# Row extrema ahead of the output scaling in VectorE's order, in a differential attention

**Profiler page.** One profiled execution on the slowest core, in us unless ns is written; L12 is line 12 of the kernel. 1 busy time (PEld: TensorE's weight loads), 2 busy tenths in 40 slices (PEclk: granted clock), 3 DMA queues, 4 the chain that ended last, 5 costly groups with the idle time before them and its releaser, 6 DMA issues.

```text
span 3365.3 us, 37736 instructions
## 1 busy us (share of the span) xinstructions
PE 2750.7 (82%) x13362; PEld 1738.2 (52%) x13362; DVE 2324.0 (69%) x4320; ACT 1250.7 (37%) x2970; POOL 971.8 (29%) x811
## 2 busy tenths in 40 slices
PE   6998899666977766868997788666796779999998
PEld 5886478333532222325583554222342557978696
DVE  4556969868898875768785467788656764567554
ACT  3222432323344432444324233333334454543353
POOL 1003324334445543444441134454344000000000
PEclk8998899888989998888999899898898899999999
DMA  8987999899999999999999799999999663676453
GB/s 300 357 319 283 379 381 415 331 392 401 416 420 427 402 417 421 389 425 386 406 364 370 287 364 399 427 427 426 384 416 405 253 229 120 244 257 218 153 200 142
DMA packets 278887, 1157.20 MB, mean 344 GB/s; under 512 B 20167, under 2 KB 21656, under 8 KB 179960
## 3 DMA queue, kind: packets, MB, share of 16 engines
q0 software_dynamic: 113408, 813.04, 58.8%
q1 hardware_dynamic: 163560, 336.07, 27.1%
q10 hardware_dynamic: 1744, 5.90, 0.4%
HBM read 1150.79 MB, written 4.13 MB: 343 GB/s over the span
## 4 chain that ended last, share of the span: by engine, by line
PE 43%; DMA 26%; DVE 15%; issue 8%; ACT 5%; POOL 1%; SPq 1%; DVEq 0%; POOLq 0%; ACTq 0%
DMA arena<-in_peer_uv,arena 19%; PE ps L1618 8%; PE ps L1115 5%; PE ps L1117 5%; PE ps L1116 5%; DVE arena L3310 4%; PE ps L1515 3%; DVE arena L3323 3%; PE ps L1323 2%; PE ps L1638 2%; PE ps L1582 2%; DMA ring<-in_w_in 1%; PE ps L1692 1%; PE ps L1219 1%; PE ps L1420 1%
## 5 line engine op out<-in xcount | busy, mean ns | idle before, releaser
L1618 PE MATMUL ps<-arena 128*128 128x512 f32 x1972 | 1063.3, 682 | 399.1 <-ACT arena L2325 378.9
L3619 POOL DMA_INDIRECT arena<-in_peer_uv,arena x732 | 905.3, 1237 | 1255.8 <-PE ps L1618 729.8
L1618 PEld LDWEIGHTS ps<-arena 128*128 128x128 f32 x1972 | 399.7, 214 | 997.4 <-ACT arena L2325 615.6
L3310 DVE CUSTOM_DVE_ANT_0 arena<-arena,hA 128x1024 f32<-128x1024 f32 x476 | 573.3, 1224 | 223.3 <-DMA arena<-in_peer_uv,arena 217.0
L2320 ACT ACTIVATE arena<-arena 128x1 f32<-128x1 f32 x768 | 155.3, 202 | 1295.1 <-DVE arena L3310 1293.8
L3310 DVE CUSTOM_DVE_ANT_0 arena<-arena,hB 128x1024 f32<-128x1024 f32 x256 | 310.9, 1226 | 152.2 <-DMA arena<-in_peer_uv,arena 148.5
L2720 DVE TENSOR_TENSOR w_lo<-ring,w_hi 128x1024 fp32r<-128x1024 f32 x208 | 251.0, 1224 | 153.6 <-ACT w_hi L2022 147.8
L3323 DVE SCALAR_TENSOR_TENSOR arena<-arena 128x1024 f32<-128x1024 f32 x233 | 298.7, 1282 | 51.4 <-ACT arena L2322 47.4
L2022 ACT ACTIVATE w_hi<-ring 128x1024 fp32r<-128x1024 f32 x208 | 218.4, 1059 | 203.8 <-DMA ring<-in_w_mlp_out 88.4
L1115 PE MATMUL ps<-hT_hi,w_hi 128*128 128x256 f32 x928 | 267.1, 288 | 12.0 <-DVE hT_lo L2728 11.3
L1117 PE MATMUL ps<-hT_hi,w_lo 128*128 128x256 f32 x928 | 264.3, 285 | 0.0
(11 more groups left out here) (424 smaller groups left out, 3445.1 us busy)
## 6 DMA issues: line engine op xcount, KB each, us to landing
arena<-in_w_mod SPq DMA_DIRECT2D x59, 1024.0 KB, 9.3
ring<-in_w_in SPq DMA_DIRECT2D x18, 2048.0 KB, 27.1
ring<-in_w_mlp_in SPq DMA_DIRECT2D x64, 512.0 KB, 5.7
ring<-in_w_mlp_out SPq DMA_DIRECT2D x64, 512.0 KB, 6.0
ring<-in_peer_wq SPq DMA_DIRECT2D x12, 2048.0 KB, 23.0
ring<-in_w_in SPq DMA_DIRECT2D x32, 512.0 KB, 7.0
hA<-in_w_mod SPq DMA_DIRECT2D x13, 1024.0 KB, 10.8
ring<-in_attn_w_qkv SPq DMA_DIRECT2D x24, 512.0 KB, 6.7
```

What stands on the lines that cost most here:

```text
L1618: mm = pe.matmul(ps[:, 6 + c, :], place(j)[:, 0:P], place(j)[:, D + c * CW:D + (c + 1) * CW], start=start, stop=stop)
L3310: dve.tensor_tensor_reduce(row, row, peer_buf[p][:, t, :], 1.0, 0.0, ALU.mult, ALU.add, dots[:, column(j):column(j) + 1]).then_inc(dot_don ...
L3619: pool.indirect_dma_start(place(j), None, A["peer_uv"], at).then_inc(uv_full[slot_of[j]], 16)
```

**Old kernel.**

- time, median of 3 runs: 3373.01 us (3371.68 to 3380.0)
- the profiled execution: span: 3365.3 us
- the profiled execution: TensorE busy: 2750.7 us (82%)
- VectorE busy: 2324.0 us (69%)
- ScalarE busy: 1250.7 us (37%)
- DMA, mean over the span: 344 GB/s
- stretch 2718 to 2771 us (attention steps): PE / DVE / ACT busy of 53 us: 40.60 / 38.12 / 33.72 us
- granted TensorE clock in that stretch: 1.00

**Computes.**

```python
def diff_attend(q, k, v, lam):
    s = jnp.einsum("bqhpd,bkhpd->bhpqk", q, k).astype(jnp.float32) * (HEAD_DIM ** -0.5)   # HEAD_DIM = 64
    p = jax.nn.softmax(s, axis=-1)
    a = p[:, :, 0] - lam * p[:, :, 1]
    return jnp.einsum("bhqk,bkhe->bqhe", a.astype(v.dtype), v)
...
o = rms_norm_2(o, subln_g) * (1.0 - lam_init)
```

**Modification.** VectorE's `maxima` becomes `biases`: one reduction by minimum whose result is the bias itself, without the multiplication that followed. For that the queries are multiplied by -1/8 when ScalarE copies them after their turning, so the scores in PSUM carry the sign and the scale, and the exponential runs with scale -1. In the loop over steps, the reduction of step j+2 stands right behind `combine(j)`, ahead of `head_out(j - 1)` and of the addition of the modulation products.

```diff
-            def turn(name, dst):
+            def turn(name, dst, scale=1.0):
...
-                                   ps[:, 4 + q, :].rearrange("p (j t) -> p j t", j=4), ACT.Copy).then_inc(tr_out, 1)
+                                   ps[:, 4 + q, :].rearrange("p (j t) -> p j t", j=4), ACT.Copy, scale=scale).then_inc(tr_out, 1)
...
-                    act.activation(prob[:, s, half, :], ps[:, b + half, :], ACT.Exp, scale=AD ** -0.5,
+                    act.activation(prob[:, s, half, :], ps[:, b + half, :], ACT.Exp, scale=-1.0,
...
-            turn("q", qT)
+            turn("q", qT, -AD ** -0.5)
...
-            def maxima(j):
+            def biases(j):
+
                 b, s = 2 + 2 * (j % 3), j % 3
                 dve.wait_ge(s_mm, j + 1)
-                st.do(dve.tensor_reduce(a_small[:, s, 0:2], ps[:, b:b + 2, :], AX, ALU.max))
-                st.settle()
-                dve.tensor_scalar(a_small[:, s, 0:2], a_small[:, s, 0:2], -AD ** -0.5, None, ALU.mult).then_inc(s_bias, 1)
+                dve.tensor_reduce(a_small[:, s, 0:2], ps[:, b:b + 2, :], AX, ALU.min).then_inc(s_bias, 1)
...
             for j in range(2):
-                maxima(j)
+                biases(j)
             for j in range(NT * AH):
                 combine(j)
+                if j + 2 < NT * AH:
+                    biases(j + 2)
                 if j:
                     head_out(j - 1)
                 if j - 1 in HEADS_AT:
                     late(HEADS_AT[j - 1], HEADS_AT[j - 1] + 1, 1, 1)
-                if j + 2 < NT * AH:
-                    maxima(j + 2)
                 if j == NT * AH - 2:
                     heads_norm(0)
```

**Predicted.** TensorE was taken to bound each changed head at 2.95 us instead of 3.55: 13 heads give 7.8 us, the first two biases 0.2 more, so 3373 - 8 = 3365 us, expected between 3360.5 and 3370.

**Outcome.** The edit saved 0.6% of the run time.

With the change the kernel took 3352.87 us (median of 5 runs, 3348.62 to 3360.19), against 3371.68 us before (median of 5, 3367.26 to 3380.0): 0.994 of the time before, 95% interval 0.9921 to 0.9959. That is 18.8 us less, and the forecast range ended at 3360.5. In a second comparison, of 12 runs against 29 of the kernel before, the medians were 3354.97 and 3368.46 us, and the ratio 0.9966 (0.9953 to 0.998), so 11.5 us of 3368.46, between 7 and 16; the two medians themselves lie 13.5 us apart, inside that interval.

What follows compares the result with a forecast made beforehand.

Steps and rivals of the forecast that it cites:

- this round: Attention head of 3.55 us: time goes round between VectorE and ScalarE, VectorE idle 0.76 us for the square before output scaling.
- TensorE's share of a step: Per head in the new order: turning 0.68, scores 1.13, value product 1.20, together 3.0; with overlap 2.85 to 3.0, taken 2.95 us.
- The modulation steps: Two of the 13 reordered heads, with modulation products between (5.68 us): given the same gain as the others, 3.55 - 2.95.
- VectorE's share: VectorE's work per attention head: 3.55 - 0.76, less about 0.08 for the multiplication, leaving 2.71 us.
- The two first biases: Start of the attention: the first two biases save 0.2 us more.
- The passing on: Behind the attention TensorE is busy and waits for little, so the gain of 8 us should reach the end.
- the factor in ScalarE's copies of the queries: Scale moved into ScalarE's copy of the queries: costs nothing, as that copy runs anyway.
- The start of the sum: Whole-kernel time before the change, taken as 3373 us, from which 8 us were subtracted.
- The rival: Reduction delays the scaling that frees TensorE's next bank: 0.46 us lost per head, 6 in all, 3379 us; slower chance 0.06.

**Why the prediction had the right mechanism and the wrong size.**

**The main cause.** The kernel gains because the row reduction no longer stands behind the output scaling. Before, a step of 3.55 us went round once between two engines: VectorE's reduction gave the bias, ScalarE ran its exponentials and then the square of the output, VectorE waited 0.76 us for that square to scale the output, and only then came the next reduction. With the reduction moved and nothing else, the step was 2.70 us, the wait for the square was gone from all steps of the loop but the two with modulation products, and the kernel took 0.997 of the time before (0.9954 to 0.9985). With the multiplication gone and the order left as it was, the step was 3.35 us, the wait was still 0.75 us, and the time was 0.9999 (0.9985 to 1.0014). The prediction named this round, and that part of it held. It rests on VectorE and ScalarE taking their lists in order: the same operations in another order moved the wait. The Trainium skill states that both are strictly first in, first out (Perfetto Trace Analysis, section Per-engine timelines); the traces here agree, with a wait of 0.76 us at the scaling in the old order and none in the new.

**The step that failed: TensorE's share of a step.** The prediction rightly had TensorE bound the new step, but sized it from the busy times of TensorE's three groups (turning, scores, product with the values: 3.0 us in all) and took 2.95 us, between 2.85 and 3.0, for some overlap. The groups follow one another every 2.58 us. With the reduction shortened from 1.22 to 0.28 us the step was still 2.59 us, so this is TensorE's own rate. In the changed kernel the records' durations add up to 2.89 us in a step of 2.58 because each runs into the next; the distance from start to start was to be taken. A small part is the reading of the rows: of the 16 turnings and 16 products averaged there, one each came behind the last reduction, in a stretch with a granted clock of 0.66, and took 1.11 and 1.91 us; without these two the sum is 2.93. The Trainium skill states that the end that the profile gives a matmul is worked out from the size of the instruction, not observed (Perfetto Trace Analysis, section Per-engine timelines). That fits durations of 2.89 us in a step of 2.58; how far it is the reason, no run here shows.

**The modulation steps.** The prediction gave the two steps with modulation products the same gain of 0.6 us as the others. They gained nothing, each from its reduction to the next: 5.68 and 5.70 us before, 5.76 and 5.69 after. In them VectorE waits for the square of an output that TensorE makes only after the products, and the new order leaves that as it was. The timeline after, around the first of them:

```profile
2722.75 1.22 DVE L3474 TENSOR_REDUCE arena<-ps 128x2 f32<-128x1024 f32 x1
...
2725.81 0.35 DVE L3467 SCALAR_TENSOR_TENSOR arena<-ps,arena 128x128 f32<-128x128 f32 x1 [1.84 <-ACT arena L2386]
2726.08 1.17 DVE L2774 TENSOR_TENSOR states<-states,ps 2x128 f32<-2x128 f32 x4
...
2728.51 1.23 DVE L3474 TENSOR_REDUCE arena<-ps 128x2 f32<-128x1024 f32 x1
```

**VectorE's share.** The prediction left VectorE 2.71 us a step, by taking 0.08 us off for the multiplication. It is 2.50 to 2.52 us where VectorE never waits, and 2.70 with the new order and the multiplication kept: the multiplication and the wait for the reduction's end in front of it cost about 0.2 us. Together with TensorE's shorter step this makes the other 11 steps 1.05 us shorter on average, where 0.6 was forecast: 11 x 1.05 = 11.6 us. The two first biases saved 0.2 us, as forecast. So the stretch from the first to the last row reduction lost 11.7 us where the forecast was 8.0.

**The passing on.** That the gain passes to the end held: from the last reduction to the end of the span it was 598.3 us before and 597.6 after. Other executions had 597.8 us with the order changed alone, 600.0 with the changed kernel again, 600.5 with its old order and 604.6 with the reduction shortened; why these differ stays open.

**The rest of the 18.8 us.** Five executions against five differed by 18.8 us. The attention explains about 12 of it, and 12 executions against 29 agree with that (11.5 us, 7 to 16). In the first pair of profiles another 6.1 us lay ahead of the attention, where the only difference is the factor in ScalarE's copies of the queries. The prediction gave this factor no cost, and that held: the copies took 0.60 us each (median) in both kernels. The same kernel run again began its attention 4.9 us later; the kernel before with nothing but the new order, and so with the same work ahead of the attention, began it 3.2 us earlier; and the changed kernel with its old order, of the same instructions outside the attention, was no faster than before (0.9999). So the 6 us are most likely chance of few executions; what moved them stays open.

**The start of the sum and the range.** The prediction took its 8 us from 3373 us, the median of three executions. The median of 29 was 3368.46, and single ones lay between 3355.86 and 3378.42. From 3368.46 the forecast gain gives 3360.5 us and the 11.7 us measured in the attention give 3356.8, where 12 executions had a median of 3354.97. From 3373 even 11.7 us give 3361.3, inside the range of 3360.5 to 3370: the time of 3352.87 left it because the gain was mis-sized by 3.7 us and because the sum started some 4.5 us too high, with executions 23 us apart not allowed for.

**The rival.** The prediction's way to a slower time, a reduction that would hold up the scaling and with it the bank that TensorE's next product needs, was not seen after: in the stretch no matmul waits for the scaling. With the order changed alone, such a wait came once, 1.0 us, in the step of the last reduction.

**What to carry to other kernels.**

In a loop over several engines, look for an operation that waits for another engine while ready work stands behind it in the same list, and put the ready work first: the wait costs nothing once it is filled, and the step falls to the rate of the fullest engine. For that rate take the distance from start to start of one engine's groups where they follow without a gap, not the sum of their durations. A gain of 10 us wants more executions than five when single ones lie 23 us apart; the stretch of the trace in which the change acts shows it far better than the total.

**What the runs showed of the hardware.**

The same program had another granted clock in its first attention steps from one execution to the next. In both profiles of the changed kernel TensorE sat idle for 2.40 us ahead of the first turning. In one the clock stayed at 1.00; in the other it was 0.53 over 3.5 us that began 0.6 us after the idle, about the lower of the two levels (1.2 of 2.4 GHz), a group of four score matmuls took 2.08 us instead of 1.13, and the stretch became 1.6 us longer. In the kernel before and with the order changed alone the same idle was longer, 2.61 and 2.60 us, and the clock behind it was 1.00, so its length alone does not tell which it will be.
